# Gated linear attention prepared inside the attention loop, and inverse roots by logarithm and exponential instead of square root and reciprocal

## The chip, the cores and the metric

One core of a Trainium2 chip runs the whole step in one launch. The metric is the device time of that launch in microseconds (us), the median over runs. About 0.2% (9 us) is what a measurement of this kernel can tell from no change.

## What is computed

A trunk of two layers works on 640 tokens (512 latent tokens and a prompt of 128) of width 1024. Every layer projects the normed tokens, runs three groups of heads side by side (gated linear attention, a convolution, ordinary attention), projects their results back, and then retrieves experts (PEER). Cut to what the change touches:

```python
la_f = log_sigmoid(gaf @ gla_a_w_f + gla_a_b_f) / GLA_NORMALIZER     # la_b likewise
bc = cumsum(chunks(log_a), axis=-2)                                  # chunks of 64 tokens
# per chunk: state (64 x 64 per head) is carried on, forwards and backwards
q_dec = qi * exp(bi); k_dec = ki * exp(-bi)
o = (lower * (q_dec @ k_dec.T)) @ vi + q_dec @ state
state = state * exp(b_last) + (ki * exp(b_last - bi)).T @ vi
...
o_gla = rms_norm(o_f + flip(o_b), gla_norm_g) * silu(gg)
u = silu(group_layer_norm(dwconv(cval * sigmoid(cgate))))
qa = rms_norm(aq, q_norm_g); ka = rms_norm(ak, k_norm_g)             # eps inside the root
```

All arithmetic is in fp32.

## The kernel before

The program is written engine by engine, with semaphores that count finished steps; each engine runs its list in the order written. Features lie on the 128 partitions and the 640 tokens along the free axis. A layer has four parts.

**Input projection** (`project`). TensorE (PE) computes 16 blocks of 128 columns, each 32 matmul records, into two PSUM pairs in turn; ScalarE (ACT) copies each out (L995). Between the blocks PE slips in the norms of five units (one of keys, four of queries): `variance(u)` after block u+5 averages squares over a head; `deviation(u)` on ACT (L990) takes the square root; `variance(u+1)` on PE waits for that (semaphore `sd_ready`); VectorE (DVE) then takes the reciprocal (L1281) and scales (L1282). In layer 0, PE also does a modulation chunk per block (`mod_chunk`, columns 128*32), 20 in all, each fed by a 2 MB load; seven of them fall into attention. GpSimd (POOL) and DVE run the two halves of the convolution meanwhile.

**Attention** (`attention`). Forty steps i, eight heads for each of five tiles of 128 queries; the first 32 steps see 640 keys, the last eight, the prompt's, 128. In its turn i, PE does `scores(i)`, `transposes(i-2)` of the softmax's result (L686) and `values(i-3)`. ACT does `softmax(i)` (L1021) and, at even i, the evacuation of the transposes of step i-2 (L1029). DVE does `maxima(i)` (L1299, L1300) and, at odd i, that of i-2 (L1308). PE's `transposes(i-1)` waits until step i-2 is evacuated, since they share a PSUM pair. ACT's logarithm for the gates (L1056, 2560 columns) stands behind the last softmax. In layer 0 a modulation chunk stands at i = 2, 6, ..., 26, between the transposes and the values, in the PSUM bank that `out_transposes` also uses.

**Gated linear attention** (`gla`) starts when all engines have ended attention (a common barrier). DVE builds the cumulative decays: L1330 once for each of four (direction, half) parts, then for each the scan L1338 and its followers to L1350. ACT takes the exponentials (L1078 to L1080), DVE multiplies them in (L1360 to L1362), PE transposes the keys, ACT copies them out (L1085). Then 36 state updates, PE into DVE (L1371, two halves of 64 partitions each); then ten output groups on PE with masks on DVE; then the norm of the result (variance on PE, root on ACT L1096, reciprocal on DVE L1384, two scalings) and a barrier. The cached states come by eight DMAs (L438), issued by the SP queue once POOL has zeroed their place (L513).

**Output projection and PEER** (`out_project`, `peer`), which the change leaves as they are.

## Time and profile before

| | |
|---|---|
| time, three runs | 4559.03 us median (4555.75 to 4562.23) |
| the profiled execution | 4560.16 us, of which its span is 4558.4 us |
| input projection, PE's blocks | 55 to 265 us (layer 0), 2339 to 2515 us (layer 1) |
| attention, first softmax to barrier | 285.6 to 421.2 us; 2537.5 to 2657.3 us |
| gated linear attention, barrier to barrier | 421.2 to 539.5 us; 2657.3 to 2775.4 us |
| output projection and PEER | 539.5 to 2318 us; 2775.4 us to the end |
| mean TensorE clock | 0.82 of full |

[...] In a timeline, a row is a run of instructions of one line: its start, its duration, and in brackets how long the engine sat idle before and what released it. A matmul in fp32 shows as two records.

### The profile page before, as it was taken

Reading aid. Unit: us, or ns where it says so; the run is one execution under the profiler, and the core shown is the slowest. Engines: PE = TensorE matmul, PEld = TensorE weight load, DVE = VectorE, ACT = ScalarE, POOL = GpSimd, SP = SyncE. Lnnn points to the kernel's source line nnn. Section 1 sums busy time; section 2 is a strip of 40 time slices with the busy share of each in tenths; the row PEclk is TensorE's granted clock in tenths of the full one; section 3 lists DMA queues with packets and bytes.
Section 4 is the critical chain, followed back from the end, with each engine's and each line's share of the span. In section 5 each row is a group of like instructions: output and inputs, shape, how many; then the busy total and the mean of one; then the engine's idle time right before and its main releaser. Section 6 shows DMA issues by size and latency. Waiting matters only on the chain.

```text
span 4558.4 us, 50026 instructions
## 1 busy us (share of the span) xinstructions
PE 2964.4 (65%) x17354; PEld 1289.0 (28%) x17354; DVE 2789.8 (61%) x6337; ACT 954.6 (21%) x2379; POOL 2699.0 (59%) x2760
## 2 busy tenths in 40 slices
PE   6997855566655565666578968455556665555555
PEld 4565521122211221222134655111212122212111
DVE  3515457667676677667535363676667766766673
ACT  2134012212221222122121331122122212211221
POOL 3700027777777777777748000577777777777775
PEclk9998678777788877877789968788878778888878
DMA  6532239999999999999931102799999999999998
GB/s 217 182 113 94 84 141 409 409 409 407 404 408 404 405 406 406 406 405 403 403 128 35 38 3 83 298 409 408 409 404 403 406 402 409 402 408 406 405 405 349
DMA packets 471181, 1450.20 MB, mean 318 GB/s; under 512 B 54165, under 2 KB 131345, under 8 KB 470801
## 3 DMA queue, kind: packets, MB, share of 16 engines
q0 software_dynamic: 368640, 1342.34, 74.4%
q1 hardware_dynamic: 102290, 104.66, 7.1%
q8 instruction: 139, 2.28, 0.2%
q14 instruction: 112, 0.92, 0.1%
HBM read 1443.62 MB, written 3.21 MB: 317 GB/s over the span
## 4 chain that ended last, share of the span: by engine, by line
PE 26%; DMA 23%; DVE 22%; POOL 15%; issue 11%; DVEq 2%; ACT 1%; SPq 0%; ACTq 0%; POOLq 0%
PE ps L551 25%; DMA arena<-in_peer_u,expert_rows 13%; DVE arena L1454 9%; DMA arena<-in_peer_v,expert_rows 9%; POOL arena L526 7%; POOL arena L534 7%; PE ps L686 1%; DVE arena L1402 1%; DVE arena L1371 1%; DVE top_indices L1401 1%; DVE arena L1433 1%; DVE arena L1436 1%; DVE chosen_pair L1438 1%; DVE top_values L1404 1%; DVE best_positions L1401 1%
## 5 line engine op out<-in xcount | busy, mean ns | idle before, releaser
L551 PE MATMUL ps<-arena 64*64 64x512 f32 (+5 forms) x14768 | 2740.3, 679 | 1430.7 <-issue 1175.7
L1454 DVE CUSTOM_DVE_ANT_0 arena<-arena,ps 128x1024 f32<-128x1024 f32 x1280 | 1526.7, 1219 | 891.3 <-DMA arena<-in_peer_u,expert_rows 887.9
L551 PEld LDWEIGHTS ps<-arena 64*64 64x64 f32 (+2 forms) x14768 | 1136.7, 179 | 3018.4 <-issue 2904.8
L526 POOL DMA_INDIRECT arena<-in_peer_u,expert_rows x1280 | 1217.9, 952 | 686.0 <-issue 306.7
L534 POOL DMA_INDIRECT arena<-in_peer_v,expert_rows x1280 | 1211.0, 946 | 412.2 <-issue 358.2
L1184 ACT ACTIVATE arena<-constants,expert_weight 128x64 f32<-128x64 f32 x1280 | 380.3, 339 | 1402.5 <-PE ps L551 1378.5
L513 POOL MEMSET arena<- 128x5632 f32 x2 | 9.6, 4792 | 372.8 <-ACTq L257 372.8
L1299 DVE TENSOR_REDUCE score_max<-ps 128x1 f32<-128x640 f32 (+1 forms) x80 | 57.4, 718 | 246.8 <-PE ps L551 246.8
L506 POOL TENSOR_SCALAR arena<-arena,vec_columns 128x512 f32<-128x512 f32 x120 | 150.4, 1264 | 10.2 <-issue 10.2
L515 POOL MEMSET arena<- 128x2048 f32 x2 | 3.6, 1806 | 226.7 <-DVEq L257 226.7
L1111 ACT ACTIVATE arena<-ps 128x256 f32<-128x256 f32 x80 | 30.7, 384 | 457.8 <-PE ps L551 444.2
L1124 ACT ACTIVATE expert_gelu<-expert_act 128x16 f32<-128x16 f32 x80 | 17.3, 216 | 439.6 <-DVE expert_act L1454 439.6
L1454 DVE DVE_READ_ACCUMULATOR2_ANT expert_act<- 128x1 f32 x1280 | 105.2, 82 | 0.0
L509 POOL TENSOR_TENSOR arena<-arena 128x640 f32<-128x640 f32 x60 | 97.2, 1619 | 8.8 <-issue 0.2
L1119 ACT ACT_TABLE_LOAD x78 | 100.1, 1283 | 1.4
L551 PE MATMUL ps<-arena,constants 1*2 1x128 f32 (+3 forms) x404 | 79.7, 425 | 31.5 <-ACT arena L990 15.4
L1124 ACT ACT_TABLE_LOAD x76 | 97.5, 1283 | 1.3
L1021 ACT ACTIVATE arena<-ps,score_neg_max 128x640 f32<-128x640 f32 (+1 forms) x80 | 56.7, 709 | 129.5 <-DVE score_neg_max L1300 124.8
L995 ACT ACTIVATE arena<-ps 128x640 f32<-128x640 f32 (+1 forms) x32 | 22.5, 704 | 279.6 <-PE ps L551 279.6
L1472 DVE TENSOR_TENSOR arena<-ps,arena 128x1024 f32<-128x1024 f32 x10 | 12.2, 1225 | 112.3 <-PE ps L551 112.3
L1271 DVE SCALAR_TENSOR_TENSOR arena<-arena,vec_columns 128x512 f32<-128x512 f32 x120 | 78.3, 727 | 0.1
L1104 ACT ACTIVATE arena<-ps 128x128 f32<-128x128 f32 x80 | 22.1, 277 | 261.6 <-PE ps L551 251.7
(162 smaller groups left out, 1819.2 us busy)
## 6 DMA issues: line engine op xcount, KB each, us to landing
arena<-in_ada_w SPq DMA_DIRECT2D x40, 1024.0 KB
arena<-in_peer_u,expert_rows POOLq DMA_INDIRECT x1280
arena<-in_peer_v,expert_rows POOLq DMA_INDIRECT x1280
arena<-in_w_in SPq DMA_DIRECT2D x32, 512.0 KB, 4.1
arena<-in_ada_w SPq DMA_DIRECT2D x4, 2048.0 KB, 18.7
arena<-in_w_out SPq DMA_DIRECT2D x4, 2048.0 KB, 7.6
arena<-in_peer_wq SPq DMA_DIRECT2D x2, 4096.0 KB, 18.7
peer_modulation<-modulation_rows SPq DMA_DIRECT2D x4, 1536.0 KB, 11.5
```

The costliest lines, as they stand in the source:

```text
L506: pool.tensor_scalar(CV[:, 0, o:o + n], src, w, None, ALU.mult)
L509: pool.tensor_tensor(CX[:, 0, :], CX[:, 0, :], CV[:, 0, :], ALU.add)
L526: pool.indirect_dma_start(UR[:, k % RING, :], None, u_rows, bass.IndirectOffsetOnAxis(ap=rows[:, g % LIVE, k:k + 1], axis=0))\
L534: pool.indirect_dma_start(VR[:, k % RING, :], None, v_rows, bass.IndirectOffsetOnAxis(ap=rows[:, g % LIVE, k:k + 1], axis=0))\
L551: return pe.matmul(out, lhsT, rhs, start=start, stop=stop)
L1119: act.activation(gexp[:, g % LIVE, :], centred[:, :], ACT.Exp, accum_out=gsum[:, g % LIVE:g % LIVE + 1]).then_inc(S["exp_done"], 1)
L1124: act.activation(gelu_h[:, :], act_h[:, :], ACT.Gelu).then_inc(S["gelu_done"], 1)
L1184: act.activation(DG[:, k % DIAGS, :], eye2, ACT.Copy, scale=w_h[:, k:k + 1])\
L1271: st.do(stt(dst, src, w, dst, ALU.mult, ALU.add))
L1299: st.link(dve.reduce_max(smax[:, i % 4:i % 4 + 1], pair(i % 2)[:, 0:keys_of(t)[1]], AX.X))
L1401: dve.max_index(inds[:, 0:8], vals[:, 0:8], src)
L1454: dve.tensor_tensor_reduce(out=UR[:, k % RING, :], in0=UR[:, k % RING, :], in1=pair(1), scale=1.0, scalar=0.0, op0=ALU.mult, op1=ALU.add, ...
```

## The change

1. Each square root with a reciprocal behind it, 9 per layer (five units, two of the convolution, two of the gated linear attention), becomes a logarithm and an exponential with scale -0.5 on ACT; DVE's reciprocal is gone.
2. The decays move into attention. ACT's logarithm of 2560 columns stands before `softmax(16)`. DVE does one part (`decay`) at i = 17, 21, 25 and 29, between `maxima(i)` and the evacuation, ACT its exponentials at i = 19, 23, 27, 31, DVE the products (`decayed`) at i = 22, 26, 30, 34.
3. The arena places move, so that the parts can be built while attention runs. The states lie in four pieces, zeroed by two memsets.
4. The modulation chunks in attention stand every three steps (i = 2, 5, ..., 20), where they stood every four.
5. In `gla`, PE transposes keys first, around the convolution's means; the updates go round four PSUM banks instead of eight; DVE scales the convolution in two pauses of the output groups.

```diff
-            n = IN_PROJECT + (i - 2) // 4
-            return n if i >= 2 and i % 4 == 2 and n < NC else None
+            n = IN_PROJECT + (i - 2) // 3
+            return n if i >= 2 and i % 3 == 2 and n < NC else None
+
+        def part_at(i, first):
+
+            return (i - first) // 4 if first <= i < first + 16 and (i - first) % 4 == 0 else None
...
                 pool.wait_ge(S["out_done"], 16 * (N_OUT * l + 2))
-                pool.memset(ST[:, :, :, :], 0.0).then_inc(S["st_zero"], 1)
+                pool.memset(at(16384, 3 * 1408), 0.0).then_inc(S["st_zero"], 1)
+                pool.memset(ST[3], 0.0).then_inc(S["st_zero"], 1)
...
-                        pe.wait_ge(S["m_row_done"], WIDE + min(NC, IN_PROJECT + (8 * t + 9) // 4 + 1))
+                        pe.wait_ge(S["m_row_done"], WIDE + min(NC, IN_PROJECT + (8 * t + 9) // 3 + 1))
...
             def gla(l):
 
-                for ct in range(2):
-                    wide(pair(ct), mean_mat, CX[:, ct, :]).then_inc(S["cx_mean"], 1)
-                for ct in range(2):
-                    pe.wait_ge(S["cx_sq"], 2 * l + ct + 1)
-                    wide(zp(ct), mean_mat, CSQ[:, ct, :]).then_inc(S["cx_var"], 1)
-                for i in range(4):
-                    if i < 2:
-                        pe.wait_ge(S["cx_sd"], 2 * l + i + 1)
-                    pe.wait_ge(S["qk_ready"], 4 * l + i + 1)
+                def kk_transposes(i):
                     for t in range(NT):
                         m = pe.transpose(zp(i)[:, P * t:P * t + P], KK[:, i, P * t:P * t + P], ident)
                     m.then_inc(S["kk_ps"], 1)
+
+                for i in range(2):
+                    kk_transposes(i)
+                for ct in range(2):
+                    wide(pair(ct), mean_mat, CX[:, ct, :]).then_inc(S["cx_mean"], 1)
+                for i in range(2, 4):
+                    pe.wait_ge(S["cx_cent"], 2 * l + i - 1)
+                    kk_transposes(i)
+                for ct in range(2):
+                    pe.wait_ge(S["cx_sq"], 2 * l + ct + 1)
+                    pe.wait_ge(S["kk_ready"], 4 * l + ct + 1)
+                    wide(zp(ct), mean_mat, CSQ[:, ct, :]).then_inc(S["cx_var"], 1)
                 pe.wait_ge(S["kk_ready"], 4 * l + 4)
                 for u, (i, ch, _n) in enumerate(UPD):
-                    if u >= 8:
-                        pe.wait_ge(S["st_ready"], NUPD * l + u - 7)
+                    if u >= 4:
+                        pe.wait_ge(S["st_ready"], NUPD * l + u - 3)
                     q = slice(64 * (ch % 2), 64 * (ch % 2) + 64)
-                    mm(PS[:, u % 8, 0:P], KKT[q, i, ch // 2, :],
+                    mm(PS[:, u % 4, 0:P], KKT[q, i, ch // 2, :],
                        VT[q, ch // 2, P * (i % 2):P * (i % 2) + P]).then_inc(S["dS_ps"], 1)
+                pe.wait_ge(S["cx_sd"], 2 * (l + 1))
...
-                    act.activation(SD, pair(0)[:, 0:NTOK], ACT.Sqrt, bias=eps_c[:, 0:1]).then_inc(S["sd_ready"], 1)
+                    st.link(act.activation(SD, pair(0)[:, 0:NTOK], ACT.Ln, bias=eps_c[:, 0:1]))
+                    act.activation(SD, SD, ACT.Exp, scale=-0.5).then_inc(S["sd_ready"], 1)
...
-                    if i == NS + 2:
+                    if i == 16:
                         act.activation(LZ[:, :, :], LZ[:, :, :], ACT.Ln, bias=1.0).then_inc(S["ln_done"], 1)
+                    j = part_at(i, 19)
+                    if j is not None:
+                        act.wait_ge(S["b_ready"], 4 * l + j + 1)
+                        act.activation(QD[:, j, :], LA[:, j, :], ACT.Exp, scale=1 / 16)
+                        act.activation(KD[j], LA[:, j, :], ACT.Exp, scale=-1 / 16)
+                        act.activation(KK[:, j, :], KK[:, j, :], ACT.Exp, scale=1 / 16).then_inc(S["ex_done"], 1)
+                        if j == 3:
+                            act.activation(e_last[:, :, :], e_last[:, :, :], ACT.Exp, scale=1 / 16)\
+                                .then_inc(S["el_ready"], 1)
                     if i < NS:
                         softmax(i)
...
+                def keys_out(i):
+                    act.wait_ge(S["kk_ps"], 4 * l + i + 1)
+                    act.activation(KKT[:, i, :, :], zp(i)[:, 0:NTOK].rearrange("p (t f) -> p t f", t=NT), ACT.Copy)\
+                        .then_inc(S["kk_ready"], 1)
+
+                act.wait_ge(S["mod_out"], 64 * stored(NC))
+                for i in range(2):
+                    keys_out(i)
                 for ct in range(2):
                     act.wait_ge(S["cx_cent"], 2 * l + ct + 1)
                     act.activation(CSQ[:, ct, :], CX[:, ct, :], ACT.Square).then_inc(S["cx_sq"], 1)
+                for i in range(2, 4):
+                    keys_out(i)
                 for ct in range(2):
                     act.wait_ge(S["cx_var"], 2 * l + ct + 1)
...
+                    st.link(act.activation(CSQ[:, ct, :], zp(ct)[:, 0:NTOK], ACT.Ln, bias=eps_c[:, 0:1]))
+                    act.activation(CSQ[:, ct, :], CSQ[:, ct, :], ACT.Exp, scale=-0.5).then_inc(S["cx_sd"], 1)
...
-                    st.link(dve.reciprocal(SD, SD))
                     stt(src, src, vec[:, g:g + 1], SD, ALU.mult, ALU.mult).then_inc(S["n_ready"], 1)
 
...
-                for i in range(NS + 3):
-                    if i < NS:
-                        maxima(i)
-                    if 2 <= i < NS + 2 and i % 2:
-                        evacuate(i - 2)
-                    if i >= 10 and i % 8 == 2:
-                        normalise((i - 10) // 8)
-
-            def gla(l):
-
-                for i in range(4):
-                    dve.wait_ge(S["ln_done"], l + 1)
-                    st.do(stt(LA[:, i, :], LA[:, i, :], 0.0, LZ[:, i, :], ALU.min, ALU.subtract))
-                st.after(st.n)
-                for ct in range(2):
-                    dve.wait_ge(S["cx_mean"], 2 * l + ct + 1)
-                    tt(CX[:, ct, :], CX[:, ct, :], pair(ct)[:, 0:NTOK], ALU.subtract).then_inc(S["cx_cent"], 1)
-                for i in range(4):
-
+                def decay(i):
+
+                    if i == 0:
+                        dve.wait_ge(S["ln_done"], l + 1)
+                    st.link(stt(LA[:, i, :], LA[:, i, :], 0.0, LZ[:, i, :], ALU.min, ALU.subtract))
                     b = QD[:, i, :]
                     st.link(dve.tensor_tensor_scan(b, scan_keep, LA[:, i, :], 0.0, ALU.mult, ALU.add))
...
+                def decayed(i):
                     hp = i % 2
                     dve.wait_ge(S["ex_done"], 4 * l + i + 1)
                     st.do(stt(QD[:, i, :], GQ[:, hp, :], 0.125, QD[:, i, :], ALU.mult, ALU.mult))
-                    st.do(tt(KD[:, i, :], GK[:, hp, :], KD[:, i, :], ALU.mult))
-                    tt(KK[:, i, :], GK[:, hp, :], KK[:, i, :], ALU.mult).then_inc(S["qk_ready"], 1)
+                    st.do(tt(KD[i], GK[:, hp, :], KD[i], ALU.mult))
+                    st.do(tt(KK[:, i, :], GK[:, hp, :], KK[:, i, :], ALU.mult))
+
+                for i in range(NS + 3):
+                    if i < NS:
+                        maxima(i)
+                    if part_at(i, 17) is not None:
+                        decay(part_at(i, 17))
+                    if part_at(i, 22) is not None:
+                        decayed(part_at(i, 22))
+                    if 2 <= i < NS + 2 and i % 2:
+                        evacuate(i - 2)
+                    if i >= 10 and i % 8 == 2:
+                        normalise((i - 10) // 8)
+
+            def gla(l):
+
+                for ct in range(2):
+                    dve.wait_ge(S["cx_mean"], 2 * l + ct + 1)
+                    tt(CX[:, ct, :], CX[:, ct, :], pair(ct)[:, 0:NTOK], ALU.subtract).then_inc(S["cx_cent"], 1)
+                def conv_scaled(ct):
+                    dve.wait_ge(S["cx_sd"], 2 * l + ct + 1)
+                    stt(CX[:, ct, :], CX[:, ct, :], vec[:, R_CNG + ct:R_CNG + ct + 1], CSQ[:, ct, :],
+                        ALU.mult, ALU.mult).then_inc(S["cx_ready"], 1)
```

The order of ACT in layer 0's input projection, around the first two units' roots (L990 before, L1000 and L1001 now; L984 and L994 are squares, L948 and L958 the modulation chunk's copy). Before:

```order
L995 ACTIVATE arena<-ps 128x640 [waits proj_ps]
L990 ACT_TABLE_LOAD
L990 ACTIVATE arena<-ps,eps_column 128x640 [waits var_ps]
L984 ACTIVATE arena<-arena 128x640 [waits proj_ev,var_ps]
L948 ACTIVATE arena<-ps 128x128 [waits mod_out,m_ps]
L995 ACTIVATE arena<-ps 128x640 [waits proj_ps]
L990 ACTIVATE arena<-ps,eps_column 128x640 [waits n_ready,var_ps]
```

Now:

```order
L1006 ACTIVATE arena<-ps 128x640 [waits proj_ps]
L1000 ACT_TABLE_LOAD
L1000 ACTIVATE arena<-ps,eps_column 128x640 [waits var_ps]
L1001 ACT_TABLE_LOAD
L1001 ACTIVATE arena<-arena 128x640 [waits act_step]
L994 ACTIVATE arena<-arena 128x640 [waits proj_ev,var_ps]
L958 ACTIVATE arena<-ps 128x128 [waits mod_out,m_ps]
L1006 ACTIVATE arena<-ps 128x640 [waits proj_ps]
L1000 ACT_TABLE_LOAD [waits n_ready]
L1000 ACTIVATE arena<-ps,eps_column 128x640 [waits var_ps]
L1001 ACT_TABLE_LOAD
L1001 ACTIVATE arena<-arena 128x640 [waits act_step]
```

Each root is now two instructions with a table load ahead of each.

The order of ACT around the gates' logarithm (L1056 before, L1067 now; L1021 and L1032 are softmax, L1029 and L1040 evacuations). Before, at the end of attention:

```order
L1021 ACTIVATE arena,softmax_sum<-ps,score_neg_max 128x128 [waits pt_ps,nmax_ready]
L1029 ACTIVATE arena<-ps 128x128 [waits o_ps,pt_ps]
L1056 ACT_TABLE_LOAD
L1056 ACTIVATE arena<-arena 128x2560
L1033 ACTIVATE arena<-ps 128x4x128 [waits ot_ps]
L1071 ACTIVATE arena<-arena 128x640 [waits cx_cent,phase]
L1071 ACTIVATE arena<-arena 128x640 [waits cx_cent]
L1074 ACT_TABLE_LOAD
```

Now, at i = 16:

```order
L1032 ACTIVATE arena,softmax_sum<-ps,score_neg_max 128x640 [waits pt_ps,nmax_ready,act_step]
L1067 ACT_TABLE_LOAD
L1067 ACTIVATE arena<-arena 128x2560
L1032 ACT_TABLE_LOAD [waits o_ready,pt_ps]
L1032 ACTIVATE arena,softmax_sum<-ps,score_neg_max 128x640 [waits nmax_ready]
L1040 ACTIVATE arena<-ps 128x640 [waits o_ps,pt_ps]
L1032 ACTIVATE arena,softmax_sum<-ps,score_neg_max 128x640 [waits pt_ps,nmax_ready]
```

The logarithm moved ahead of a softmax, and brings a load for itself and one for the softmax behind it.

The order of DVE in attention, an even turn and an odd one (L1299 and L1317 are maxima, L1308 and L1326 the evacuation). Before:

```order
L1299 TENSOR_REDUCE score_max<-ps 128x1 [waits p_ready,s_ps]
L1300 TENSOR_SCALAR score_neg_max<-score_max 128x1 [waits dve_step]
L1308 COPY arena<-ps 128x640 [waits o_ps,pt_ps]
L1299 TENSOR_REDUCE score_max<-ps 128x1 [waits p_ready,s_ps]
L1300 TENSOR_SCALAR score_neg_max<-score_max 128x1 [waits dve_step]
```

Now, at i = 21:

```order
L1317 TENSOR_REDUCE score_max<-ps 128x1 [waits p_ready,s_ps]
L1318 TENSOR_SCALAR score_neg_max<-score_max 128x1 [waits dve_step]
L1340 SCALAR_TENSOR_TENSOR arena<-arena 128x640
L1342 SCALAR_TENSOR_TENSOR arena<-constants,arena 128x640 [waits dve_step]
L1347 COPY gla_chunk_decay<-arena 128x10 [waits dve_step]
L1349 TENSOR_TENSOR arena<-arena 128x640
L1350 COPY arena<-arena 128x640
L1326 COPY arena<-ps 128x640 [waits dve_step,o_ps,pt_ps]
L1317 TENSOR_REDUCE score_max<-ps 128x1 [waits p_ready,s_ps]
L1318 TENSOR_SCALAR score_neg_max<-score_max 128x1 [waits dve_step]
```

Five instructions of a decay stand between the maximum and the evacuation.

## Rows read from the trace of the kernel before

**Rows 1.** The page, part 2: busy share of the DMA engines in 40 slices.
```profile
DMA  6532239999999999999931102799999999999998
```

**Rows 2.** Chain of waits, layer 0's attention: start us, us, what.
```profile
318.16 0.70 PE ps L686 x5
318.86 2.34 PE ps L551 x14
```

**Rows 3.** Timeline of ACT, layer 1's attention: start us, us, instruction, [idle before, releaser].
```profile
2598.14 0.80 ACT L1021 ACTIVATE arena<-ps,score_neg_max 128x640 f32<-128x640 f32 x1 [2.15 <-DVE score_neg_max L1300]
...
2598.92 0.69 ACT L1029 ACTIVATE arena<-ps 128x640 f32<-128x640 f32 x1
```

**Rows 4.** Timeline of PE, same stretch.
```profile
2600.02 0.77 PE L686 MATMUL ps<-constants,arena 128*128 128x128 f32 x5
...
2609.57 0.76 PE L686 MATMUL ps<-constants,arena 128*128 128x128 f32 x5
```

**Rows 5.** Timeline of DVE, same stretch.
```profile
2607.57 0.82 DVE L1308 COPY arena<-ps 128x640 f32<-128x640 f32 x1
```

**Rows 6.** Timeline of ACT, end of layer 0's attention.
```profile
418.04 2.34 ACT L1056 ACTIVATE arena<-arena 128x2560 f32<-128x2560 f32 x1
```

**Rows 7.** Timeline of DVE, layer 0's gated linear attention.
```profile
421.23 3.03 DVE L1330 SCALAR_TENSOR_TENSOR arena<-arena 128x640 f32<-128x640 f32 x4 [1.87 <-ACTq L257]
...
426.30 1.48 DVE L1338 TENSOR_TENSOR_SCAN arena<-constants,arena 128x640 f32<-128x640 f32 x1
...
429.27 1.49 DVE L1338 TENSOR_TENSOR_SCAN arena<-constants,arena 128x640 f32<-128x640 f32 x1
...
435.68 1.49 DVE L1338 TENSOR_TENSOR_SCAN arena<-constants,arena 128x640 f32<-128x640 f32 x1
...
439.11 4.15 DVE L1354 RECIPROCAL arena<-arena 128x640 f32<-128x640 f32 x1
...
461.12 21.85 DVE L1371 SCALAR_TENSOR_TENSOR arena<-arena,gla_chunk_decay,ps 64x64 f32<-64x64 f32 x72 [3.12 <-PE ps L551]
...
538.59 0.82 DVE L1387 TENSOR_TENSOR arena<-arena 128x640 f32<-128x640 f32 x1
```

**Rows 8.** Timeline of PE, layer 0's gated linear attention.
```profile
421.25 4.28 PE L551 MATMUL ps<-arena,constants 128*128 128x512 f32 x8 [0.72 <-ACTq L257]
...
483.02 41.12 PE L551 MATMUL ps<-arena 64*128 64x128 f32 x240 [4.06 <-DVE arena L1371]
```

**Rows 9.** Stretches of 4 us, layer 0: busy us, then clock, DMA share, GB/s.
```profile
400.00:404.00 4.00, 4.00 (x28) 3.21 (x27) 2.17 (x5) 1.71 (x5) 0.00 (x0) 1.00 0.37 143
...
412.00:416.00 4.00, 2.89 (x16) 2.15 (x17) 1.95 (x9) 2.61 (x11) 0.00 (x0) 0.85 0.00 0
...
496.00:500.00 4.00, 4.00 (x28) 3.33 (x26) 0.76 (x2) 0.00 (x0) 0.00 (x0) 0.50 0.00 0
...
544.00:548.00 4.00, 4.00 (x10) 1.78 (x9) 0.00 (x0) 0.00 (x0) 0.00 (x0) 0.94 1.02 417
```

**Rows 10.** Timeline of ACT, layer 0's input projection.
```profile
125.41 1.28 ACT L990 ACT_TABLE_LOAD   x1
...
126.70 0.79 ACT L990 ACTIVATE arena<-ps,eps_column 128x640 f32<-128x640 f32 x1
```

**Rows 11.** Timeline of PE, layer 0's input projection.
```profile
127.64 2.06 PE L551 MATMUL ps<-arena,constants 128*128 128x512 f32 x4 [2.99 <-ACT arena L990]
...
129.64 2.82 PE L551 MATMUL ps<-arena,cond_silu 128*32 128x128 f32 x64
...
143.20 2.18 PE L551 MATMUL ps<-arena,constants 128*128 128x512 f32 x6 [1.57 <-ACT arena L990]
...
145.31 1.96 PE L551 MATMUL ps<-arena,cond_silu 128*32 128x128 f32 x64
```

**Rows 12.** DMA queue of SP, layer 0's states: start us, us to issue, instruction.
```profile
426.07 5.00 SPq L438 DMA_DIRECT2D arena<-in_state_gla  x8
```

**Rows 13.** DMA issues from 420 to 440 us: KB each, median us to landing.
```profile
arena<-in_state_gla SPq DMA_DIRECT2D x8, 16.0 KB, 2.0
```

60 lines of the change are left out of this document (21 added, 39 removed).

## The prediction

> **What bounds the kernel now.** I read the page first, for the DMA line in 40 slices [rows 1]: the slices of PEER stand at 9 throughout, so both PEER parts (2 x about 1780 us) wait for DMA bytes that the change leaves alone. What can move lies in the stretches of low DMA share: input projection, attention, gated linear attention. Then the chain of waits. In attention it runs along PE alone, 0.70 us of transposes and 2.34 us of the rest, 3.04 us a step [rows 2]: ACT and DVE have spare time in a turn, 2.15 us on ACT [rows 3]. Then the timelines of `gla`: DVE works through decays, reciprocals and products from the barrier at 421.2 us until the first state update at 461.12, DVE sets the 21.85 us of updates [rows 7], and PE the 41.12 us of the output groups [rows 8]. Last the stretches of 4 us, for the clock: 1.00 in full attention, 0.85 as the prompt's steps begin, and 0.50 in the output groups although PE is busy 4.00 of 4.00 us there; it is 0.94 again in the output projection with its full-width matmuls [rows 9]. So here a busy engine alone did not bring the clock back to 2.4 GHz: through the output groups' matmuls of 64 rows or 64 columns it stayed at 1.2 GHz, and behind them, with matmuls of 128 x 128, it rose. That reading decides this case.
>
> **Gated linear attention (the gain).** From barrier to first update it takes 461.12 - 421.2 = 39.9 us now. The decays (four stretches of 2.97 or 3.43 us, 3.03 us of L1330), two reciprocals of 4.15 us and the products leave the place [rows 7]. What is late next is one of two. (a) PE: four groups of transposes, 4 x 0.76 [rows 4] = 3.1 us, the two means and the two variances at 4.28 us a pair at the low clock [rows 8], 8.6 us, and 0.8 us for a subtraction and a square between: 12.5 us; bounds 10 (all at 2.4 GHz) and 13.8 (all at 1.2). (b) the states, which SP issues from 426.07 for 5.00 us [rows 12] and which land 2.0 us later [rows 13]: 433.1, or 11.8 us after the barrier; the zeroing ahead of them covers as many columns as before. I take 12.5: gain 27.4 us. The updates stay at 21.85 us, since DVE sets them and four banks are enough for it. Output groups stay at 41.1 us and 0.50, since the updates before them are 64 rows high too. Two scalings of 0.9 us in them are hidden by PE. The tail, 539.41 - (483.02 + 41.12) = 15.3 us, loses the two reciprocals and gains logarithms, exponentials and loads: copy and square 1.4, load 1.28, first root 0.8 + 1.28 + 0.8 = 2.9, second 1.28 + 0.8 + 1.28 + 0.8 = 4.2, last scaling and product 1.7: 11.4 us, gain 3.9 [rows 7, 8, 10]. Together 31.3 us a layer, **-63 us**.
>
> **Input projection (a loss).** PE's `variance(u+1)` waits for the root of u. The square root costs a load of 1.28 us and 0.79 us [rows 10], and only the first unit pays the load: PE is idle 2.99 us before the second variance and 1.57 us before the next ones [rows 11]. Each root is now load, Ln, load, Exp: 4.16 us on ACT, by the order above. The idle becomes 4.16 + 0.8 = about 5.0 us at all four places: +2.0 and 3 x +3.4 = 12.2 us a layer. The reciprocal that leaves DVE (4.15 us, x5) is worth nothing here, since DVE's result is wanted only a block later. The clock adds to it: behind the idle of 2.99 us the variance has 2.06 us for 4 records and the next chunk 2.82 us for 64, against 2.18 for 6 records and 1.96 for 64 behind the idle of 1.57 [rows 11], so such an idle costs about 1.7 us more. Eight places in both layers will have it where one has it now: 7 x 1.7 = 12. 2 x 12.2 + 12 = **+36 us** (bounds +24 and +45). [...]
>
> **Attention (the stalls).** ACT's logarithm stands at i = 16 with its load and the softmax's: 1.28 + 2.34 + 1.28 = 4.90 us [rows 6, 10]; 2.15 us is ACT's idle time, 0.41 us lies between the evacuation's end (2599.61) and PE's transposes (2600.02) [rows 3, 4]: PE stands 2.3 us. A decay on DVE lies ahead of the evacuation on which PE's next transposes wait: parts 0 and 1 cost 0.76 + 2.97 = 3.73 us, parts 2 and 3 0.76 + 3.43 = 4.19 [rows 7]. The slack is 2609.57 - 2608.39 = 1.18 us [rows 4, 5] less 0.14 for the semaphore: 1.04. So 2.7 us (part 1) and 3.15 twice; part 0 at i = 17 falls into the logarithm's stall; about 1.6 us where a turn's products and a normalisation meet. Layer 1: 2.3 + 2.7 + 6.3 + 1.6 = 12.9 us. In layer 0 the chunk at i = 20 waits besides for the copy of tile 1's outputs, one turn closer than before: +2.7, 15.6. Had PE's clock stayed, that would be **+29 us**. ACT's exponentials (1.9 us) and DVE's products (2.3 us) fit into a turn's idle time.
>
> **Attention (the clock).** It will not stay. Attention's scores have 64 rows and its values 64 columns, like the output groups that run at 0.50 although PE never rests [rows 8, 9]; only PE's steadiness holds 1.00. A stall of 2.3 us and up is what cost the clock in the projection [rows 11], and here nothing dense follows. At 1.2 GHz a step of 3.04 us costs at most 3.04 us more; I take 2.7, since a tenth of it is waits that do not scale (a stall, in turn, then vanishes behind PE). Layer 1 loses it in step 16 or 17: 15 full steps x 2.7 = 41, the prompt's steps and the last transposes 4, the first stall 2.3: +47. In layer 0 the dense chunks can bring it back until the last, at i = 20: stalls 7.8, 11 steps x 2.7 = 30, one or two steps lost on the way 4, prompt 4: +46. Together **+93 us**; bounds +29 (it never falls) and 2 x 60 = +120 (doubled everywhere, stalls on top).
>
> **The sum.** 36 + 93 - 63 = +66 us against the profiled execution's 4560.16 us; the median lies 1.1 us lower: 4559 + 66 = **4625 us**. A measurement of this kernel can tell about 0.2% (9 us) from no change.
>
> **Rivals.** (1) The clock comes back after each stall, as it did within a block in the projection [rows 11]: stalls 29 and, at some five stalls a layer, 1.5 us each, 15: 36 + 44 - 63 = +17, 4576. Against it: there it rose behind matmuls of 128 x 128, which attention lacks. Chance 0.10. (2) The clock does not fall at all at 5 us of idle, in neither part: 24 + 29 - 63 = -10, 4549, the other side. It decides where a stall of 2 to 5 us leaves the level alone; for it, attention itself stands at 1.00 with half-empty matmuls [rows 9]; against it, the projection's 2.82 us for 1.96 [rows 11]. 0.05. (3) Besides (2), `gla` enters its output groups at 2.4 GHz, because PE's transposes and means now stand packed ahead of the updates: 41.1 us become about 21, twice: 4549 - 41 = 4508. Against: 21.85 us of small updates lie between. 0.03. [...] 0.04. (5) The loads between Ln and Exp do not happen, 4595: 0.02. (6) The change doesn't shorten `gla` as it says, because the zeroing or the state transfers come late and DVE waits for them up to 15 us a layer, with the clock low in attention: about 4655. 0.03.
>
> **How the numbers follow.** The forecast has 0.73, its own range 4590 to 4650 by the bounds of its two losing terms. Leaving out (2), (3), (4) and half of (6), the range is 4570 to 4655. Slower by over 0.2%: forecast, (1), (4), (5), (6) less a margin, 0.90; within 0.2%: (2) with its margin, 0.04; faster 0.06.
>
> **What would show it.** In the changed profile: a table load ahead of every Ln and every Exp; PE idle about 5 us before four variances of each layer's projection; PE idle 2.3 us before transposes around i = 17; from there the clock at 0.50 until the barrier, in layer 1 above all, with steps of 5.7 us; DVE's first update 12 to 14 us behind the barrier; `gla` 87 us from barrier to barrier for 118.2; output groups still about 41 us at 0.50. I am wrong if the clock stands at 1.00 in attention between stalls, if PE does not stall at the decays, or if the first update comes later than 20 us after the barrier.

## The result, and the profile after

The changed kernel took 4631.28 us, the median of four runs (4629.33 to 4633.89), against 4560.36 us for the kernel before in its four: a ratio of 1.0158, 95% interval 1.0145 to 1.0172. The forecast was 4625. Its profiled execution has a span of 4628.7 us, 70.3 more than before. By stretch (in us; the first softmax is taken at the table load ahead of it, 284.3 us in layer 0 before, and a barrier at the end of the engines' wait for it):

| stretch | before | after | difference | forecast |
|---|---|---|---|---|
| to the first softmax, layer 0 | 284.3 | 303.8 | +19.5 | +18 |
| first block to first softmax, layer 1 | 196.8 | 215.2 | +18.4 | +18 |
| attention, layer 0 | 136.9 | 181.9 | +45.0 | +46 |
| attention, layer 1 | 121.0 | 171.9 | +50.9 | +47 |
| gated linear attention, layer 0 | 118.3 | 86.4 | -31.9 | -31.3 |
| gated linear attention, layer 1 | 118.1 | 85.8 | -32.3 | -31.3 |

The six terms add up to 69.6 us; 0.7 us lie elsewhere. The start of layer 0's attention varies by itself: five profiled kernels that are the same up to there (the one before and four of the runs below) had it at 280.9 to 286.7 us.

The clock is given as in the traces, as the granted share of full speed, the mean over a stretch (1.00 from 2644 to 2648 us of the changed kernel's profile, 0.50 from 2652 on, 0.57 in the stretch between, in which it fell). The 2.4 GHz and 1.2 GHz of the prediction and the expectations are names for 1.00 and 0.50; no trace shows a frequency.

**Projection.** ACT's timeline around the first root (start, duration, line), where [rows 10] had one load and one square root:

```profile
125.67 0.70 ACT L1006 ACTIVATE arena<-ps 128x640 f32<-128x640 f32 x1 [8.54 <-PE ps L556]
126.39 1.28 ACT L1000 ACT_TABLE_LOAD   x1
127.68 0.79 ACT L1000 ACTIVATE arena<-ps,eps_column 128x640 f32<-128x640 f32 x1
128.50 1.28 ACT L1001 ACT_TABLE_LOAD   x1
129.79 0.74 ACT L1001 ACTIVATE arena<-arena 128x640 f32<-128x640 f32 x1
```

And PE's, the rows that answer to [rows 11]:

```profile
130.67 2.47 PE L556 MATMUL ps<-arena,constants 128*128 128x512 f32 x4 [5.04 <-ACT arena L1001]
133.07 3.55 PE L556 MATMUL ps<-arena,cond_silu 128*32 128x128 f32 x64
...
150.83 4.18 PE L556 MATMUL ps<-arena,constants 128*128 128x512 f32 x6 [5.04 <-ACT arena L1001]
```

PE is idle 5.04 us before the variance, where it was 2.99 and 1.57. Behind it the same six records take 4.18 us where they took 2.18, and the granted clock is 0.50 from 152 to 156 us: it has fallen. The load takes 1.28 us and its function follows 0.01 us behind, as in [rows 10]. One load does not serve a root's Ln and Exp here: the ten Ln (L1000) and the ten Exp (L1001) of the two layers' projections have ten loads each.

**Attention.** PE's timeline in layer 1 around i = 17, to be held against [rows 2, 4]:

```profile
2640.63 0.77 PE L691 MATMUL ps<-constants,arena 128*128 128x128 f32 x5
2641.23 2.50 PE L556 MATMUL ps<-arena 128*128 128x64 f32 x14
2643.66 0.77 PE L691 MATMUL ps<-constants,arena 128*128 128x128 f32 x5
2644.26 2.50 PE L556 MATMUL ps<-arena 128*128 128x64 f32 x14
2649.30 1.30 PE L691 MATMUL ps<-constants,arena 128*128 128x128 f32 x5 [2.54 <-ACT arena L1040]
2650.39 4.66 PE L556 MATMUL ps<-arena 128*128 128x64 f32 x14
2654.99 1.33 PE L691 MATMUL ps<-constants,arena 128*128 128x128 f32 x5
2656.11 4.66 PE L556 MATMUL ps<-arena 128*128 128x64 f32 x14
```

One stall of 2.54 us; before it a step is 3.03 us (2640.63 to 2643.66), behind it 5.69 (2649.30 to 2654.99). The stretches of 4 us (busy us of PE, its loads, DVE, ACT and POOL, then the granted clock) show that it stays so, with PE full:

```profile
2644.00:2648.00 4.00, 2.76 (x18) 2.02 (x16) 1.91 (x5) 3.96 (x4) 0.00 (x0) 1.00 0.00 0
2648.00:2652.00 4.00, 2.70 (x14) 2.73 (x14) 3.72 (x6) 2.04 (x5) 0.00 (x0) 0.57 0.00 0
2652.00:2656.00 4.00, 4.00 (x12) 2.62 (x13) 1.32 (x3) 0.00 (x0) 0.00 (x0) 0.50 0.00 0
```

It is 0.50 in every further stretch up to the barrier at 2760.9. In layer 0 the same stall was followed by a chunk and 1.00 came back (0.50 from 376 to 380 us, 0.73 from 380 to 384, 1.00 from 384 on). There PE then waited 2.41 us ahead of the chunk at i = 20 and kept its clock (1.00 in each stretch from 384 to 404 us, and the chunk took 1.96 us), and lost it at the decay of part 1, up to the barrier (0.50 in every stretch from 408 us on):

```profile
404.82 0.73 PE L691 MATMUL ps<-constants,arena 128*128 128x128 f32 x5 [2.80 <-DVE arena L1326]
405.40 4.07 PE L556 MATMUL ps<-arena 128*128 128x64 f32 x14
409.40 1.33 PE L691 MATMUL ps<-constants,arena 128*128 128x128 f32 x5
```

**Gated linear attention.** DVE's timeline in layer 0, for the updates of [rows 7], and PE's output groups, for those of [rows 8]:

```profile
497.62 21.77 DVE L1394 SCALAR_TENSOR_TENSOR arena<-arena,gla_chunk_decay,ps 64x64 f32<-64x64 f32 x72 [4.79 <-DMA arena<-in_state_gla]
```

```profile
519.53 41.08 PE L556 MATMUL ps<-arena 64*128 64x128 f32 x240 [1.72 <-DVE arena L1394]
```

The first update starts 11.9 us behind the barrier (485.7), and what ends the wait is the DMA of the states. PE had begun its first state matmuls at 495.75, 10.0 us behind the barrier.

### The profile page after: what moved, and what is told of

The parts are those of the page before. It is cut to its first block, busy times and chain, and to the rows that moved or that the text cites. A ratio compares the mean times of both kernels' runs of the same rounds, so it can differ in the third digit from the quotient of the medians.

```text
span 4628.7 us, 50058 instructions
## 1 busy us (share of the span) xinstructions
PE 3071.7 (66%) x17354; PEld 1360.7 (29%) x17354; DVE 2706.4 (58%) x6319; ACT 1008.5 (22%) x2429; POOL 2685.5 (58%) x2762
## 4 chain that ended last, share of the span: by engine, by line
PE 23%; DMA 22%; DVE 19%; issue 18%; POOL 14%; ACT 2%; DVEq 1%; SPq 1%; POOLq 0%; ACTq 0%
PE ps L556 23%; DMA arena<-in_peer_u,expert_rows 13%; DVE arena L1478 9%; DMA arena<-in_peer_v,expert_rows 8%; POOL arena L531 7%; POOL arena L539 7%; DVE arena L1426 1%; DVE arena L1394 1%; DVE top_indices L1425 1%; DVE arena L1457 1%; DVE arena L1460 1%; DVE chosen_pair L1462 1%; DVE top_values L1428 1%; DVE best_positions L1425 1%; DVE top_indices L1430 0%
## 5 line engine op out<-in xcount | busy, mean ns | idle before, releaser
L556 PE MATMUL ps<-arena 64*64 64x512 f32 (+5 forms) x14768 | 2815.5, 686 | 1411.2 <-issue 1173.3
L556 PEld LDWEIGHTS ps<-arena 64*64 64x64 f32 (+2 forms) x14768 | 1187.5, 183 | 3024.9 <-issue 2922.4
L1317 DVE TENSOR_REDUCE score_max<-ps 128x1 f32<-128x640 f32 (+1 forms) x80 | 57.4, 717 | 302.0 <-PE ps L556 302.0
L556 PE MATMUL ps<-arena,constants 1*2 1x128 f32 (+3 forms) x404 | 91.1, 456 | 53.9 <-ACT arena L1001 40.3
L1032 ACT ACTIVATE arena<-ps,score_neg_max 128x640 f32<-128x640 f32 (+1 forms) x80 | 56.7, 709 | 193.2 <-DVE score_neg_max L1318 99.0
L691 PE MATMUL ps<-constants,arena 128*128 128x128 f32 x336 | 72.5, 355 | 11.6 <-ACT arena L1040 5.8
```

The lines of the kernel that those rows point to most:

```text
L556: return pe.matmul(out, lhsT, rhs, start=start, stop=stop)
L691: m = pe.transpose(pair(2)[:, P * s:P * s + P], PR[:, i % 2, P * s:P * s + P], ident)
L1317: st.link(dve.reduce_max(smax[:, i % 4:i % 4 + 1], pair(i % 2)[:, 0:keys_of(t)[1]], AX.X))
```

## The experiments

Every median is to be held against the kernel before on the same chip, 4558 to 4560 us.

**One stall alone.** The logarithm's place is changed in the kernel before, nothing else.

```diff
-                    if i == NS + 2:
+                    if i == 16:
                         act.activation(LZ[:, :, :], LZ[:, :, :], ACT.Ln, bias=1.0).then_inc(S["ln_done"], 1)
```

> The kernel before with one line changed: ACT's logarithm of the gates stands at i = 16 of attention and no longer behind the last softmax. Nothing else of the change is in it; the decays stay in the gated linear attention. Theory (a stall costs PE its clock, and attention does not win it back): layer 1 stalls 2.5 us once, the granted clock is 0.50 from there to the barrier, 15 steps x 2.7 + 4 + 2.5 = +47 us; in layer 0 the dense modulation chunk at i = 18 brings the clock back, so +2.5 and two slow steps, +8 us. Together +55, 4615 us. Rival (a stall costs what it lasts, and the clock returns by itself): +5 to +8 in all, 4566 us, and 1.00 in both layers within 4 us behind the stall.

Measured: 4618.95 us, ratio 1.0127 (1.0110 to 1.0143). Attention went from 121.0 to 170.3 us in layer 1 and from 136.9 to 145.6 in layer 0. Its stretches of 4 us, two in layer 1 (just behind the stall, and 90 us later) and three in layer 0:

```profile
2606.00:2610.00 4.00, 4.00 (x13) 2.62 (x13) 0.98 (x2) 0.00 (x0) 0.00 (x0) 0.50 0.02 4
...
2694.00:2698.00 4.00, 4.00 (x19) 3.66 (x19) 1.27 (x3) 1.01 (x5) 0.00 (x0) 0.50 0.00 0
...
353.00:357.00 4.00, 4.00 (x12) 2.46 (x11) 0.95 (x2) 0.00 (x0) 0.00 (x0) 0.50 0.00 0
357.00:361.00 4.00, 4.00 (x78) 3.18 (x77) 0.03 (x1) 1.76 (x4) 0.00 (x0) 0.68 0.00 0
361.00:365.00 4.00, 4.00 (x30) 3.33 (x30) 2.62 (x5) 0.80 (x2) 0.00 (x0) 1.00 0.73 233
```

The same instruction at the same step costs 49 us in one layer and 9 in the other. What differs is the modulation chunk (among the 78 records from 357 to 361); whether such work is what raises the clock is tested next. One moved instruction alone costs 60 us, where the whole change costs 71.

**What brings the clock back.** Five matmuls on constants were put behind that stall in layer 1, once on all 128 rows of the array and once on 64.

```diff
+            def dense(bank, n):
+                for _ in range(n):
+                    mm(PS[:, bank, :], mean_mat, CST[:, 896:1408])
...
+                    if l == 1 and i in (18,):
+                        pe.wait_ge(S["ot_ready"], NT * l + (i - 12) // 8 + 1)
+                        dense(7, 5)
                     if 3 <= i < NS + 3:
                         values(i - 3)
```

> The kernel of the run ln_at_16, and in layer 1 alone, at i = 18, five matmuls of 128 x 128 x 512 on constants into a PSUM bank that nobody reads. A matmul like these takes 1.06 us at 2.4 GHz and about 1.9 at 1.2 GHz (1.32 and 2.47 us for 640 columns in the traces). Theory: dense work raises the clock as the chunks do in layer 0, and attention then holds it: layer 1 costs 2.5 + two slow steps 5.4 + the filler 5 to 10 = +15 instead of +47; in all +23, 4583 us. Rival (something other than density keeps the clock low once it fell, such as the mix of work in layer 1): the filler adds its own 10 us, 4625 us.

```diff
-                    mm(PS[:, bank, :], mean_mat, CST[:, 896:1408])
+                    mm(PS[:, bank, :], mean_mat[0:64, :], CST[0:64, 896:1408])
```

> The run ln_at_16_dense with the five matmuls on 64 rows of the array instead of 128 (64 x 128 x 512, at the same place, as long at either clock, and PE as busy). Theory (what raises the clock is how full the array is, not that PE is busy): they do not raise it, run at 1.2 GHz for about 8.5 us, and layer 1 stays at 0.50 to the barrier: ln_at_16's 4619 + 8.5 = 4627 us. Rival (any uninterrupted long matmuls raise it; attention's and the output groups' fail for being short): as ln_at_16_dense, 4578 us.

Measured: 4578.24 us (ratio 1.0043, 1.0026 to 1.0060) with the full ones, 4621.75 (1.0137, 1.0120 to 1.0154) with the half ones. PE's timeline with the full matmuls:

```profile
2605.68 5.47 PE L551 MATMUL ps<-constants 128*128 128x512 f32 x10
2610.99 2.50 PE L551 MATMUL ps<-arena 128*128 128x64 f32 x14
2613.42 0.77 PE L691 MATMUL ps<-constants,arena 128*128 128x128 f32 x5
```

and with the half ones:

```profile
2606.68 8.90 PE L551 MATMUL ps<-constants 64*128 64x512 f32 x10
2615.51 4.82 PE L551 MATMUL ps<-arena 128*128 128x64 f32 x14
2620.27 1.33 PE L691 MATMUL ps<-constants,arena 128*128 128x128 f32 x5
```

A filler of 5.47 us brought the clock back to 1.00, in every stretch of 4 us from 2608 to 2660 us (attention 132.8 us for 170.3); the other, as many matmuls of as many columns, as uninterrupted and 8.90 us long, left it at 0.50 in every stretch from 2600 to 2724 us (179.5 us). Being busy was not enough in this place: on 128 rows of the array the clock rose, on 64 it did not.

**The projection's roots.** Undone, and moved.

```diff
-                    st.link(act.activation(SD, pair(0)[:, 0:NTOK], ACT.Ln, bias=eps_c[:, 0:1]))
-                    act.activation(SD, SD, ACT.Exp, scale=-0.5).then_inc(S["sd_ready"], 1)
+                    act.activation(SD, pair(0)[:, 0:NTOK], ACT.Sqrt, bias=eps_c[:, 0:1]).then_inc(S["sd_ready"], 1)
...
+                    st.link(dve.reciprocal(SD, SD))
```

> The changed kernel with the five roots of the input projection as square root and reciprocal again; all else as changed. Theory: the projections lose 19.5 and 18.4 us of what they gained in length, 38 us, of which 24 are idle time of PE and 14 the clock behind it: 4593 us. Rival (the clock costs nothing here): -24, 4607 us. Attention and the gated linear attention should not move.

```diff
                 for b, (dst, w, _c) in enumerate(BLOCKS):
+                    if 0 <= b - 6 < NU:
+                        deviation(b - 6)
                     act.wait_ge(S["proj_ps"], NB * l + b + 1)
...
-                    if 0 <= b - 6 < NU:
-                        deviation(b - 6)
```

> The changed kernel with one thing in another order: in the input projection ACT does the root of a unit (Ln and Exp with their loads, as changed) before it evacuates the next block, and no longer behind it. The root's input is there a whole block earlier, and PE is busy for 11 us with that block. No work is taken away. Theory (what costs in the projection is the place of the root on PE's path, not its loads): the 38 us that the projections gained go, and the idle times of the kernel before, 3.0 + 3 x 1.57 us a layer, too: 4631 - 38 - 15 = 4578 us, PE idle before no variance. Rival (ACT's evacuation comes late by 4.2 us and PE waits for that instead): 4631 us or more.

Measured: 4589.43 us (1.0070, 1.0053 to 1.0087) with square roots, 4572.49 (1.0035, 1.0023 to 1.0047) with the roots ahead. Undone, the term is 42 us where 38 were read from the trace. The profile has layer 1's projection back at 196.8 us to the tenth and layer 0's softmax at 280.6 us, 3.7 earlier than in the kernel before; those 4 us lie within the spread of that start (280.9 to 286.7). And all of the term is place: with every Ln, Exp and load still there but ahead of the evacuation, PE runs on without a gap before a variance, at 1.00 in layer 0 from 124 to 164 us, and the 59 us gained take the idle times of the kernel before with them (layer 1's projection: 186.7 us for 196.8). Its timeline in layer 0, to be held against the idle 5.04 above:

```profile
128.25 8.92 PE L556 MATMUL ps<-arena 128*128 128x512 f32 x32
137.00 2.10 PE L556 MATMUL ps<-arena,constants 128*128 128x512 f32 x6
139.04 1.95 PE L556 MATMUL ps<-arena,cond_silu 128*32 128x128 f32 x64
```

**Which stall matters.** Two more edits on the stalls. In the first, the changed kernel has its logarithm before attention:

```diff
+                st.link(act.activation(LA[:, :, :], LA[:, :, :], ACT.Exp, scale=-1.0))
+                values_out(0)
+                act.activation(LA[:, :, :], LA[:, :, :], ACT.Ln, bias=1.0).then_inc(S["ln_done"], 1)
...
-                    if i == 16:
-                        act.activation(LZ[:, :, :], LZ[:, :, :], ACT.Ln, bias=1.0).then_inc(S["ln_done"], 1)
```

> The changed kernel without its first stall: ACT computes the gates' logarithm before attention's first softmax, beside PE's dense values projection, as ln(1 + exp(-z)) in place; the signs behind it are turned, and DVE's L1340 (0.76 us a part) falls away. The decays stay at i = 17, 21, 25, 29 between maximum and evacuation and now take 2.97 or 3.43 us, so PE stalls 1.9 us at the first two and 2.4 at the others. Theory (any stall of about 2 us costs the clock for the rest of layer 1's attention): the stall removed gives back next to nothing, the clock is 0.50 from the first decay on: 2.5 + 4 x 0.7 and a step or two of clock a layer, in all 5 to 12 us less than the changed kernel, 4622 us. Rival (the logarithm's stall was the one that cost the clock, and 1.9 us are survived): 60 us less or more, 4570 us.

Measured: 4618.33 us (1.0130, 1.0113 to 1.0147), 13 less than the changed kernel, next to nothing as the theory had it. Its first decay now does what the logarithm did (PE's timeline, layer 0; the clock is 0.72 from 396 to 400 us and 0.50 from 400 to 412):

```profile
398.69 1.30 PE L691 MATMUL ps<-constants,arena 128*128 128x128 f32 x5 [1.94 <-DVE arena L1323]
399.78 4.67 PE L556 MATMUL ps<-arena 128*128 128x64 f32 x14
404.38 1.33 PE L691 MATMUL ps<-constants,arena 128*128 128x128 f32 x5
```

In the second, the kernel before has its logarithm in quarters:

```diff
-                    if i == NS + 2:
-                        act.activation(LZ[:, :, :], LZ[:, :, :], ACT.Ln, bias=1.0).then_inc(S["ln_done"], 1)
+                    if i in (16, 20, 24, 28):
+                        j = (i - 16) // 4
+                        st.link(act.activation(LZ[:, j, :], LZ[:, j, :], ACT.Ln, bias=1.0))
+                        if j == 3:
+                            act.sem_inc(S["ln_done"], 1)
```

> The kernel before with ACT's logarithm in four pieces of 640 columns, at i = 16, 20, 24 and 28; each brings its load and the softmax's: 1.28 + 0.65 + 1.28 = 3.2 us for 2.15 idle and 0.41 slack, a stall of about 0.65 us, four times a layer. Against the run ln_at_16 it has more loads and as much work, but no stall over 1 us. Theory (the clock falls when PE stops for long enough, not because ACT reloads tables): it mostly stays at 1.00, 2 x 3 = +6 us, 4565 us; a stall may by its moment still cost the clock in one layer, up to +45. Rival (every stall loses it): as ln_at_16, +60, 4619 us.

Measured: 4584.67 us (1.0051, 1.0035 to 1.0068), six runs from 4573.89 to 4627.18. This was a miss. The stall is 1.00 us and not 0.65, and in the profiled execution, the longest of the six (4627.18), it sufficed:

```profile
2610.72 2.50 PE L551 MATMUL ps<-arena 128*128 128x64 f32 x14
2614.23 1.30 PE L686 MATMUL ps<-constants,arena 128*128 128x128 f32 x5 [1.00 <-ACT arena L1029]
2615.32 4.67 PE L551 MATMUL ps<-arena 128*128 128x64 f32 x14
```

Neither the theory's 4565 nor the rival's 4619 holds. In this execution each of the four stalls of 1.00 us cost the clock: the one shown, in layer 1 (0.53 from 2614 to 2618 us, 0.50 behind), and three in layer 0, each until the next chunk (0.50 from 357, 377 and 397 us, and 1.00 again from 365, 389 and 409 us); a stall of 0.66 us in layer 0 left it at 1.00 (413 to 425 us). The spread of 53 us suggests that 1.00 us is not enough in every execution, which one profile can't show. That a short stall is harmless falls.

**The move without its stalls.** The gated linear attention as changed, square roots in the projection, the logarithm ahead of attention as in the first of these two runs, and the decays where DVE had waited for over 5 us anyway (67.25 us before the first maximum of layer 0 and 5.62 before each of the next two, in the kernel before): two ahead of the first maximum, one behind each of the first two.

```diff
+                decay(0)
+                decay(1)
                 for i in range(NS + 3):
                     if i < NS:
                         maxima(i)
-                    if part_at(i, 17) is not None:
-                        decay(part_at(i, 17))
-                    if part_at(i, 22) is not None:
-                        decayed(part_at(i, 22))
+                    if i < 2:
+                        decay(2 + i)
+                    if i in (8, 12, 14, 16):
+                        decayed((8, 12, 14, 16).index(i))
                     if 2 <= i < NS + 2 and i % 2:
                         evacuate(i - 2)
+                    if i in (9, 13, 15, 17):
+                        decayed_keys((9, 13, 15, 17).index(i))
```

> The changed kernel's gated linear attention, its roots included, without what stalls PE: square roots in the projection as in the run sqrt_in_projection; the gates' logarithm before the first softmax as in ln_early_only; the four decays on DVE before the first maximum and behind the first two, where DVE has been idle for over 5 us a turn; exponentials on ACT at i = 5, 7, 9, 11, products on DVE two in an even turn and one in an odd turn behind the evacuation. Theory (the loss is PE's stalls and the clock behind them, nothing else of the move): attention at 1.00 and as long as before (137 and 121 us), gated linear attention as in the changed kernel, 32 us a layer less: 4559 - 64 = 4495 us. Rival (moving the work into attention costs by itself, through ACT, DVE or chunks every three steps): attention 15 to 45 us longer a layer, 4525 us and up.

Measured: a median of 4519.47 us over ten runs (0.9917, 0.9888 to 0.9946), which fell into two groups, five at 4498 to 4502 and five at 4537 to 4546. PE's timeline in layer 0 shows one stall that the edit had left in, before the chunk at i = 20:

```profile
366.41 0.76 PE L691 MATMUL ps<-constants,arena 128*128 128x128 f32 x5
369.58 3.18 PE L556 MATMUL ps<-arena,cond_silu 128*32 128x128 f32 x64 [2.41 <-ACT arena L1043]
```

That is the wait which the prediction named for the chunks every three steps. The chunk before it took 1.95 us and this one 3.18 us, so the clock fell in the wait; this profile (4501.10) is of the faster group, and there the clock is back at 0.98 from 372 to 376 us and at 1.00 behind. The next run has every four steps again (`(i - 2) // 4`, `i % 4 == 2`, as before):

> The run decays_early with the modulation chunks of layer 0 every four steps again. There the chunk at i = 20 waited 2.41 us for ACT's copy of tile 1's outputs, and the runs fell in two groups, about 4500 and 4538 us. Theory (that wait is a stall like the others, which costs the clock in layer 0 or not by its moment, as no chunk follows it): only the first group is left, with its attention of 137 us in layer 0: 4495 us, within 5. Rival (the chunks' spacing is not what parts the groups): two groups again, 40 us apart.

Measured: 4493.32 us (0.9856, 0.9841 to 0.9871), four runs within 4492 to 4500. Four runs alone could have fallen into one group by luck; a profile of the slower group, further below, shows what parts the groups. The gated linear attention is 86.2 and 86.1 us long here, 64 us less than before, and the whole gained 66: the preparation inside attention is worth its 64 us once it stalls nobody.

**The clock in the output groups.** The changed kernel with four full matmuls before them:

```diff
                 pe.wait_ge(S["cx_sd"], 2 * (l + 1))
+                dense(7, 4)
                 pe.wait_ge(S["st_ready"], NUPD * (l + 1))
```

> The changed kernel, and in both layers, between the last state update and the first output group, four matmuls of 128 x 128 x 512 on constants into a PSUM bank that nobody reads. They cost 4 to 8 us, of which 2.4 lie beside VectorE's last four updates. Theory: they raise the clock to 1.00 and the output groups hold it, as attention does in the kernel before: 41.1 us become about 21 to 24; -15 us a layer, 4601 us. Rival (the output groups let it fall again, or never get it): 41 us as before and +2 to +6 a layer, 4640 us.

Measured: 4607.67 us (1.0109, 1.0092 to 1.0126), 24 less than the changed kernel. PE's timeline in layer 0, for the 41.08 us above:

```profile
528.26 5.82 PE L556 MATMUL ps<-constants 128*128 128x512 f32 x8
534.01 1.26 PE L556 MATMUL ps<-arena 64*128 64x128 f32 x16
535.60 21.58 PE L556 MATMUL ps<-arena 128*128 128x64 f32 x224 [0.33 <-DVE arena L1408]
```

The same 240 records take 23.2 us. The output groups hold 1.00 here once they are given it (0.93 from 532 to 536 us, 1.00 in every stretch from 536 to 560), as attention does in the kernel before (1.00 from 303 to 411 us); in the kernel before they did not win it (0.50 in every stretch from 484 to 524 us). The gated linear attention is 14.4 and 14.5 us shorter. 11 us of that went again in layer 0's attention (192.7 us for 181.9), which the edit does not touch: behind the same stall of 2.54 us the same chunk took 3.64 us in both profiles, but in the changed kernel the clock was back at its end (1.00 from 384 us), and here it stayed at 0.50 until the next chunk (0.72 from 404 to 408 us, 1.00 from 408 to 412). So a chunk does not bring the clock back every time.

**All of it together.** First on the run with chunks every three steps, with eight banks for the updates and two loads fewer behind the output groups:

```diff
-                    if u >= 4:
-                        pe.wait_ge(S["st_ready"], NUPD * l + u - 3)
+                    if u == 12:
+                        pe.wait_ge(S["cx_sd"], 2 * (l + 1))
+                    if 4 <= u < 12:
+                        pe.wait_ge(S["st_ready"], NUPD * l + u - 3)
+                    elif u >= 16:
+                        pe.wait_ge(S["st_ready"], NUPD * l + u - 7)
...
-                pe.wait_ge(S["cx_sd"], 2 * (l + 1))
+                pe.wait_ge(S["st_ready"], NUPD * l + 29)
+                dense(4, 4)
                 pe.wait_ge(S["st_ready"], NUPD * (l + 1))
...
-                    st.link(act.activation(OSD[:, hp, :], pair(hp)[:, 0:NTOK], ACT.Ln, bias=eps_c[:, 0:1]))
-                    act.activation(OSD[:, hp, :], OSD[:, hp, :], ACT.Exp, scale=-0.5).then_inc(S["og_sd"], 1)
+                    st.do(act.activation(OSD[:, hp, :], pair(hp)[:, 0:NTOK], ACT.Ln, bias=eps_c[:, 0:1]))
+                st.after(st.n)
+                for hp in range(2):
+                    act.activation(OSD[:, hp, :], OSD[:, hp, :], ACT.Exp, scale=-0.5).then_inc(S["og_sd"], 1)
```

> The run decays_early with three edits in the gated linear attention: the four dense matmuls before the output groups as in dense_before_outputs; the updates go round eight banks again once the convolution's variances are read, so that the dense matmuls lie beside DVE's last seven updates (4.2 us); the two last roots as Ln, Ln, Exp, Exp, two loads fewer on the path. Theory: 14 us a layer by the clock as in dense_before_outputs, 2 to 4 by the cover, 2.6 by the loads: 4495 - 29 - 6 - 5 = 4455 us. Rival (the clock falls again in the output groups, since nothing else changed there): 4490 us.

Measured: 4484.65 us (0.9820, 0.9780 to 0.9859), in the same two groups (4463 and 4469, 4500 and 4505); the lower lies 7 to 14 us above the expected 4455. The profile is of the upper group. PE's timeline in layer 0, at the chunk at i = 20:

```profile
372.05 2.76 PE L556 MATMUL ps<-arena,cond_silu 128*32 128x128 f32 x64 [2.41 <-ACT arena L1053]
374.74 0.60 PE L556 MATMUL ps<-arena,constants 1*2 1x128 f32 x8
375.27 4.82 PE L556 MATMUL ps<-arena 128*128 128x64 f32 x14
```

The wait is the same 2.41 us as in the faster group's profile, and the clock falls in both. There the chunk brought it back and the 14 records behind it took 2.60 us; here it did not, they take 4.82 us, the clock is 0.50 in every stretch up to the barrier, and layer 0's attention ends 40 us later (466.4 us for 426.3). That is the distance of the groups.

Then with chunks every four steps and the roots ahead, as logarithm and exponential:

> The changed kernel with its roots as logarithm and exponential, and all repairs: roots ahead of the evacuation (roots_ahead), logarithm and decays where PE and DVE do not wait for them and chunks every four steps (decays_early_four), dense matmuls before the output groups, eight banks, two loads fewer in the last roots (early_dense). Theory: terms add, since each removes a stall of its own: gated linear attention -64, its clock and cover -36, projection's idle times -15: 4559 - 115 = 4444 us, in one group. Rival (with the projection shorter, something behind it waits, as POOL's convolution for DVE's decays, and the gain of the projection is lost in attention, or costs the clock): 4459 us or more, with a spread of 40.

Measured: 4438.32 us, five runs from 4436.77 to 4440.84, a ratio of 0.9733 (0.9720 to 0.9747) to the kernel before: 121 us less than before and 193 less than the changed kernel, with all that the change moves and adds still in it, and 6 us less than the theory's 4444. Attention is 139.0 and 122.9 us long and the gated linear attention 67.6 and 68.1. PE's timeline in layer 1's gated linear attention: the filler, and behind it the output groups at 1.00 (from 2624 to 2648 us).

```profile
2599.45 17.17 PE L556 MATMUL ps<-arena 64*128 64x128 f32 x64 [2.47 <-DVE arena L1408]
2616.56 6.11 PE L556 MATMUL ps<-constants 128*128 128x512 f32 x8
2622.59 1.26 PE L556 MATMUL ps<-arena 64*128 64x128 f32 x16
2624.18 21.58 PE L556 MATMUL ps<-arena 128*128 128x64 f32 x224 [0.33 <-DVE arena L1416]
```

## Why the prediction was right

- **Which part is bound by what.** Right: the output projection and PEER moved by less than 2 us in either layer, and all but 0.7 us of the difference lies in the three stretches.
- **Gated linear attention, -63.** Measured -64.2. Of the two that could be late next, the states (11.8 forecast, 11.9 measured) ended last and not PE, which was ready after 10.0 us for a forecast of 12.5: it had its clock back for part of the chain (0.50 from 485 to 489 us, 1.00 from 493 to 497; its second eight records of 128 x 512 took 2.33 us, the first 4.03). The sum named the wrong one of the two, at a cost of 0.6 us. The tail was as summed (11.5 us for 11.4).
- **Projection, +36.** Measured +38. The idle of about 5.0 us was 5.04 at three places of a layer and 5.03 at the fourth. These idle times are 25 us of the 38, and the 13 that are left are the clock behind them, for a forecast of 12.
- **Attention's stalls.** The logarithm's was 2.54 us for 2.3, and the others went about as forecast: part 0 behind the logarithm showed nothing, part 1 was 2.80 for 2.7 in layer 0, the wait at i = 20 was 2.41 for 2.7, and at 0.50 the decays' stalls nearly vanish (in layer 1 0.12 us of idle time in the stretch from 2676 to 2680 us, then 0.57 and 0.58). The 0.14 us for the semaphore is the distance from the end of DVE's L1362 (451.38) to PE's transposes (451.52) in the kernel before.
- **Attention's clock, +93.** Measured +96. This was the step on which the sign hung: with +29 in its place the sum is +2. The run with one moved instruction shows it by itself: 49 us for one stall in layer 1, 9 in layer 0. A step became 5.69 us for a forecast of 5.7. That layer 0's attention came within 1 us of its forecast is partly luck: four profiled kernels with the same attention had it at 181.0, 181.9, 182.4 and 192.7 us.
- **The reading of [rows 9].** "Busy alone does not bring it back" was an inference from the output groups. The two fillers turn it into something measured: the clock was 1.00 behind the one on 128 rows of the array and 0.50 behind the one on 64.
- **Rivals.** (1) and (2) fall with the clock at 0.50 in layer 1 in every stretch to the barrier; in layer 0 it did come back behind the first stall, in a chunk. (3) is wrong as a forecast and right as a mechanism: the output groups do hold 1.00, but in these runs only behind full matmuls. (4), with a chance of 0.04, took a table load for dearer than the 1.28 us of [rows 10]: no run shows such a load, the changed kernel's 209 (177 before) took 1.28 us each. (5) falls with a load at each function of a root; no run shows the saving that its 4595 stands on, and what the changed kernel showed are ten loads for ten Ln and ten for ten Exp. (6) falls with a gain as large as summed.

The weakest place was the size of stall that matters. The prediction took "2.3 us and up" from [rows 11], which show only that an idle time of 2.99 us did it and one of 1.57 did not. In attention 1.94 us did it too, and 1.00 us did it in the execution profiled, while 2.41 us ahead of a chunk did not in the changed kernel's. Nor did 3.00 us in layer 1's projection of the kernel before (2406 us), where the variance behind took 1.32 us and the clock stayed at 1.00. So the length of a stall alone does not decide, and what does beside it stays open.

Two smaller things were off. The bounds of the two losing terms give 4549 to 4661 us by the prediction's own numbers and not its "4590 to 4650". And DVE's first update came 11.9 us behind the barrier, just outside the "12 to 14" named as a sign.

## What to carry to other kernels

Before work is moved onto an engine that "has idle time", compare its length with the slack of the one step that the bound engine waits for, and price a stall of PE by what its clock does afterwards: here 2.54 us of waiting cost 49. Look in the stretches for a PE that is full at 0.50: if many of its matmuls use half the array (here 160 of the 240 records), some full ones ahead of them may pay for themselves (5.8 us of fillers for 17.9 here, 14 net). And put work whose input is early ahead of the work whose input is late: the five roots of a layer, with ten table loads where there was one, then leave PE no idle time before a variance.

## What was not expected of the hardware

- The level of PE's clock has a memory in this kernel: identical steps take 3.03 or 5.69 us, depending on one stall before them, and the low level lasted from there to the barrier, 112 us later.
- Five fp32 matmuls of 128 x 128 x 512 took 5.47 us and the clock rose in them (0.54 from 2604 to 2608 us, 1.00 from 2608 on); on 64 rows they took 8.90 us at a constant 0.50.
- One and the same idle time can go either way: with 2.41 us ahead of the chunk at i = 20 one kernel ran in two groups 38 us apart, and in one without it. At 2.54 us in layer 1 all seven kernels profiled with it lost the clock.
